# Product order of the second gate/up block, order of key page loads, and place of the first attention scores

## The chip, the cores and the metric

The kernel runs on one core of a Trainium2 chip. The time is device microseconds of that core for one launch. TensorE is called PE here, VectorE DVE, ScalarE ACT, GpSimd POOL, and SyncE SP; SP issues most DMAs.

## The reference

A two-layer decoder runs one step over 1024 prompt positions and 8 sample positions, width 1024, in float32:

```python
# layer 0: S5 mixer, then FFN
x = x + s5_mixer(rmsnorm(x))
x = x + (silu(h @ wg) * (h @ wu)) @ wd          # h = rmsnorm(x), D_FF = 2816
# shared keys and values
k = rope_partial((kv_in @ w_k).reshape(b, l, 8, 2, 64), pos)
v = (kv_in @ w_v).reshape(b, l, 8, 128)
# layer 1: differential attention, then FFN
q = rope_partial((h @ w_q).reshape(b, l, 8, 2, 64), pos)
s = einsum("bqhcd,bkhcd->bhcqk", q, k) * 64 ** -0.5     # causal mask
p = softmax(s); w = p[:, :, 0] - lam * p[:, :, 1]
o = einsum("bhqk,bkhe->bqhe", w, v)
x = x + (rmsnorm(o) * (1 - lam_init)) @ w_o
x = x + swiglu(rmsnorm(x))
```

The 8 samples attend to two cached pages each of 128 keys (`cache_k`) and values (`cache_v`), picked by `page_table`, besides their own new key and value.

## The kernel before

Activations lie transposed, features on 128 partitions, and the 1032 positions are three chunks of 344 columns (n = 0, 1, 2). Each float32 matmul of the projections and FFNs is made of three: high by high, high by low and low by high part, where a tile's high part is its rounding to fp32r and the low part the rest. Weights come in units of 128 x 1024. SP loads unit u into slot u % 4 of `w_raw`, POOL splits it into `w_hi` and `w_lo` (`split`, lines 728 and 731) and raises `w_split`; PE raises `w_used` when a unit is done with. Units 82 to 105 are queries, keys and values; SEG1 is 108.

**Gate/up blocks.** An FFN (f = 0 and 1) has FT = 22 blocks of gate and up weights. A block does 128 hidden features for all three chunks. Chunks 0 and 1 go by a block scheme with seven products (P1 to P7) of sums of the quadrants A11, A12, A21, A22 and of mixed activations, chunk 2 by four plain products (G1, G2, V1, V2). Each product is 4 x 3 matmuls of 344 columns, and PE takes them in the order STEPS, the first block of each FFN in the order STEPS0 (both at the top of the file, printed in the change below). P2 and P3 add into the banks of P1 and P5, P7 and P4 into that of P6. So values in between are taken out as they pass: ACT copies P1 into `tmp[:, 3]` (`first_product`, line 902), raising `st_p1`; DVE makes u2 = P6 + P1 and u3 = (P6 + P7) + P1 in `part`, raising `st_ev`. P2 waits for `st_p1`, P7 and P4 for u2 and u3. `past(B, step)` gives the count of `st_step` after a product, and other engines wait on it, some to write the next block's quadrant into a slot that a product has freed (FREED).

ACT, in block b, does first_product(b) (from b = 1 on), the store of block b - 1, the high halves of the next block's S1, A11, S2, A21, then silu of chunk 0, S3, A12, silu of chunk 2, A22, silu of chunk 1, S4. DVE does u2, the low half of A11, the gate of chunk 0, the low half of A21, u3 and so on (`block`, DVE). POOL makes the sums S1 to S4 and their low halves (`block_sums`). All of these run one behind another in their queues.

**Projections.** Queries, keys and values are 24 tiles in 12 pairs; a pair takes three chunks, so there are 36 steps of 48 matmuls. DVE evicts each step from PSUM into `stage` (line 1564, `kv_evicted` rises by 2), and step s of PE waits for the eviction of step s - 3. ACT stores tiles to DRAM (`kt`, `qt`, `vt`). Behind every second eviction from step 19 on, DVE runs `key_products(b)` for sample b: both key pages (`kpg`) times the sample's query (`qb`), and sums; it waits there for the pages. `kpg` is one buffer, so SP's `load_keys(b)` waits until key_products(b - 1) is done (`d_red`). SP interleaves these loads with unit loads: b = 0 to 3 behind units 101, 103, 105 and 107, b = 4 to 7 among the loads of head 0 and 1.

**Attention.** 64 steps v, 8 per head. `scores(v, x)` writes the scores of half x on PE, DVE takes the negated row maximum (`row_max`), ACT the exponential (`prob`), DVE mixes both halves (`wmix`), PE transposes it (`turn`, line 2605), ACT evicts (`wT`), PE multiplies by the values. Head 0's values are first transposed by `values()` and copied by ACT (`v_rows`, line 1259). `prob` lies in the memory of `act_hi`, which the projections still read.

Of the kernel before, what the change touches and what calls it, by code (L numbers as in the profile page):

```python
# [30 lines left out]
P = 128  # L31
# [3 lines left out]
NS = 8  # L35
# [64 lines left out]


def past(B, step):
    return NSTEP * B + (STEPS if B % FT else STEPS0).index(step) + 1


def build(nc, d):
    ctx = ExitStack()
    with ctx:
# [384 lines left out]
        def _(sp):  # L493
# [124 lines left out]
            def load_keys(b):  # L618
                sp.wait_ge(d_red, b * 2 + 1)
                sp.dma_start(qb[:], d["qrow"][b:b + 1, :].to_broadcast([P, DM])).then_inc(qb_in, 16)  # L620
                for j in range(NPG):
                    page = sp.value_load(ptab[0:1, b * 2 + j:b * 2 + j + 1], min_val=0, max_val=d["n_pages"] - 1)
                    sp.dma_start(kpg[:, j, :], d["cache_k"][ds(page, 1)].rearrange("o p n -> (o p) n")
                                 ).then_inc(kpg_in[j], 16)

            for u in range(SEG1 - 8, SEG1):
                sp.wait_ge(w_split, u - 3)
                load_unit(u)
                if u == SEG1 - 7:
                    sp.wait_ge(kv_roped, 2)  # L630
                    sp.wait_ge(d_qout, 16)
                if u % 2:
                    load_keys((u - SEG1 + 7) // 2)


            k_v = d["kt"].rearrange("a m j t -> a (m j) t")
# [26 lines left out]
            sp.wait_ge(rope_out, 64)  # L663
            for x in range(4):
                sp.wait_ge(kv_out[x], n_qk[x])
            load_keys(4)
            load_key_rows(0, 0)
            load_keys(5)
            load_queries(0, 0, qd_first)
            load_keys(6)  # L670
            load_key_rows(1, 1)
            sp.wait_ge(w_split, SEG1)
            for par in range(2):
                sp.wait_ge(kv_out[par], n_qk[par] + 16)
                load_value_rows(par, par)
            load_keys(NS - 1)
            sp.wait_ge(kv_evicted, 6 * 3 * KT // 2)
            load_queries(1, 1)

# [164 lines left out]
        def _(act):  # L844
# [384 lines left out]
            def rows_of(x):  # L1229
                return x.rearrange("a m j t -> m a j t")  # L1230

            for tt in range(3 * KT):
                if tt == KT - 2:
                    for n in range(NC):
                        act.wait_ge(kv_ready, 3 * KT // 2 - 3 + n + 1)
                        high(2, 4, n * KT, n * KT + KT)
                slot, rot = slots[tt]
                which, m = (rows_of(d["qt"]), rows_of(d["kt"]), d["vt"])[tt // KT], tt % KT
                if not rot:
                    act.wait_ge(kv_evicted, max(6 * (tt // 2) + 6, 12))  # L1240
                    act.dma_start(which[m], stage[:, slot, :]).then_inc(kv_out[slot], 16)
                if m == 2 and tt // KT != 2:
                    act.wait_ge(kv_roped, 1 + tt // KT)
                    for x in range(2):
                        act.dma_start(which[x], roped[:, x, :]).then_inc(rope_out, 16)
                if tt == KT + 2:
                    act.wait_ge(smp_pe, AT_QT)
                    a.activation(qrow[:].rearrange("b c m j -> b m c j"),
                                 pair[3][0:NS, :].rearrange("b (m c j) -> b m c j", m=8, c=HC), ACT.Copy
                                 ).then_inc(d_qrow, 1)  # L1250
                    act.wait_ge(d_qrow, 1)
                    act.dma_start(d["qrow"], qrow[:].rearrange("b c m j -> b (c m j)")).then_inc(d_qout, 16)

            def v_rows():
                act.wait_ge(a_vt, 1)
# [26 lines left out]
            def step(v, h, i):  # L1285
                w = (i + 1) * 64
                at = KT * h + i
                for x in range(2):
                    act.wait_ge(a_max, v * 2 + (x + 1))
                    if v >= 2:  # L1290
                        act.wait_ge(a_mix, v - 1)
                    a.activation(by_key(prob[:, v % 2, x, 0:2 * w]), by_bank(pair[x][:], w), ACT.Exp, bias=nmx[:, v % 2, x:x + 1],
                                 accum_out=sums[:, x, at:at + 1]).then_inc(a_exp, 1)
                if v >= 2:
                    evict(v - 2)
                if v >= 3:
                    out(v - 3)
                if h and v % KT == 2:
                    out_squares(h - 1)
                if v == 53:  # L1300
                    rms(0, 48, 1)
                    act.wait_ge(smp_dve, AT_SSQ)
                    a.activation(oS2[:], oS2[:], ACT.Sqrt, scale=1.0 / P, bias=eps_t[:]).then_inc(smp_act, 1)
                if v == 6:
                    act.wait_ge(smp_dve, AT_S2)
                    a.activation(p2[:], bank[5][:, 0:2 * P + 1], ACT.Exp, bias=dsc[:, 0:1], accum_out=dsc[:, 1:2]
                                 ).then_inc(smp_act, 1)
                if v == 7:
                    act.wait_ge(smp_pe, AT_W)
                    a.activation(wtok[:].rearrange("p a b -> p (a b)"), bank[5][:, 0:192], ACT.Copy).then_inc(smp_act, 1)  # L1310
# [3 lines left out]
                act.wait_ge(on_sum, summed)  # L1314
                a.activation(orst[:, first:last], oss[:, first:last], ACT.Sqrt).then_inc(on_std, 1)

            v_rows()
            attention_steps(act, step)
            evict(62)
            evict(63)  # L1320
# [35 lines left out]
        def _(dve):  # L1356
# [557 lines left out]
            norm_into_blocks(0, 1, 0, 2, lambda n: glu(KT - 2, n), lambda n: glu(KT - 1, n))  # L1914
            ffn(0)
            norm_behind_down(0, 2, 1, 1)
            seen = [0, 0, 0, 0]
            KEY_STEPS = range(19, 19 + 2 * NS, 2)
            for kvq_tile in range(3 * KT):
                p = kvq_tile // 2  # L1920
                if kvq_tile % 2 == 0 and p >= 2:
                    dve.wait_ge(d_smp, kvq_tile - 2)
                    for x in range(2):
                        dve.wait_ge(kv_out[slots[kvq_tile + x][0]], seen[slots[kvq_tile + x][0]])
                    for n in range(NC):
                        dve.wait_ge(kv_ready, 3 * p + n + 1)
                        evict(n, 2 * n, slots[kvq_tile][0], HD ** -0.5 if kvq_tile < KT else 1.0)
                        if kvq_tile == KT - 2:
                            low(2, 4, n * KT, n * KT + KT)
                        if 3 * p + n in KEY_STEPS:  # L1930
                            key_products(KEY_STEPS.index(3 * p + n))
# [25 lines left out]
            c.step(tt(lamt[:, 4:5], lamt[:, 3:4], lamt[:, 2:3], ALU.subtract))  # L1957
            c.step(v_.tensor_scalar(lamt[:, 4:5], lamt[:, 4:5], LAM_INIT, None, ALU.subtract))
            neglam = lamt[:, 4:5]

            def row_max(v, x):
                dve.wait_ge(a_s, v * 2 + (x + 1))
                w = (KT - v % KT) * 64
                v_.tensor_reduce(nmx[:, v % 2, x:x + 1], pair[x].rearrange("p (g n) -> p g n", g=2)[:, :, 0:w], axis=AXY, op=ALU.max,  # L1964
                                 negate=True).then_inc(a_max, 1)

            def out_sums(h):
                dve.wait_ge(a_sq, h + 1)
# [94 lines left out]
            N3 = [P, NS, HC]  # L2063
            tt(newl[:], bc(tmpd[:, 64:72], 2, N3), bc(sel[:], 1, N3), ALU.mult).then_inc(smp_dve, 1)

            row_max(0, 0)
            row_max(0, 1)
            attention_steps(dve, step)
            dve.wait_ge(smp_act, AT_HI)
            tt(act_lo[:, :, SEQ:T].rearrange("p h b -> p b h"), oS[:],  # L2070
# [41 lines left out]
        def _(pe):  # L2112
# [241 lines left out]
            def block(f, b, w, beside):  # L2354
# [19 lines left out]
                        last = t_.matmul(out, wl, rhs[k][0], start=False, stop=k == HK - 1, skip_group_check=True)  # L2374
                    last.then_inc(st_step, 1)

                for name in STEPS if b else STEPS0:
                    if name == "P1":
                        pe.wait_ge(st_lo_a, n4 + 1)
                        if b >= 2:  # L2380
# [138 lines left out]
            ffn(0, 0, first_chunks, 2)  # L2519


            def projections(x, w):

                pe.wait_ge(w_split, U_KVQ + x + 2)
                for n in range(NC):
                    if w:
                        pe.wait_ge(at_lo, 24 * w + 8 * n + 8)
                    pe.wait_ge(kv_evicted, 3 * (x - 2) + 2 * n + 2)
                    pair_of_units(n, U_KVQ + x, kv_ready)

            pe.wait_ge(dn_added, DN0 + 264)
            first_pairs(U_KVQ, 1, kv_evicted, lambda s: 2 * s + 2, kv_ready,
# [2 lines left out]
            for x in range(4, 3 * KT - 2, 2):  # L2535
                projections(x, 2 if x == KT else 0)
                if x == KT:
# [1 line left out]
                    for m in range(KT):  # L2539
                        last = t_.transpose(pair[3][0:NS, m * P:(m + 1) * P], qS[:, m, :], ident[:])  # L2540
                    last.then_inc(smp_pe, 1)
            projections(3 * KT - 2, 0)


            def values():

                pe.wait_ge(hd_in[0], 144)
                for kb in range(KT):
                    last = t_.transpose(pair[2][:, kb * P:(kb + 1) * P], vT[:, 0, kb * P:(kb + 1) * P], ident[:])
                last.then_inc(a_vt, 1)  # L2550

            def scores(v, x):

                h, i = v // KT, KT - 1 - v % KT
                par = h % 2
                if v % KT == 0:
                    pe.wait_ge(hd_in[par], 144 * (h // 2 + 1))
                if v:
                    pe.wait_ge(a_exp, v * 2 + (x - 1))
                w = (i + 1) * 64  # L2560
                for g in range(2):
                    rows = slice(64 * g, 64 * g + 64)
                    ins = mm(bank[2 * x + g][:, 0:w], (qd[par] if h else qd_first)[rows, x, i * P:(i + 1) * P], kh[rows, par, x, 0:w], True, False)
                    if v == 0 and x == 0 and g == 0:
                        ins.then_inc(w_used, 1)
                for g in range(2):
                    rows = slice(64 * g, 64 * g + 64)
                    last = mm(bank[2 * x + g][:, w - 64:w], identb[rows, :], maskb[rows, :], False, True)
                last.then_inc(a_s, 1)
# [97 lines left out]
                mm(bank[5][:, 0:64], ones[:], oS2[:].rearrange("p b h -> p (b h)"), True, True).then_inc(smp_pe, 1)  # L2667


            pe.wait_ge(kv_evicted, 9 * KT - 2)  # L2670
            scores(0, 0)
            scores(0, 1)
            pe.wait_ge(kv_evicted, 9 * KT)
            values()
            attention_steps(pe, step)
# [211 lines left out]
```

## Time and profile before

| | us |
|---|---|
| median of 3 runs | 2431.46 (2429.26 to 2432.09) |
| the profiled execution | 2430.99 |
| its span, first to last instruction | 2429.0 |
| PE busy | 2353.9 (97%) |
| DVE busy | 1508.6 (62%) |
| POOL busy | 843.3 (35%) |
| ACT busy | 750.5 (31%) |
| PE's share of the chain that ended last | 80% |

The first FFN's blocks lie from about 368 to 830 us, query, key and value projections from 1080 to 1360, attention from 1360 to 1620, the second FFN's blocks from about 1700. A timeline row gives start, duration, engine, line, operation, the tile written and the tiles read, and in brackets the idle time before it with what ended it. Busy matmuls overlap: one of 344 columns is written as 0.32 us, and the next starts 0.157 us after it. PEclk is the granted clock of PE in parts of full speed.

### The profile page before, as it was taken

How to read it: one execution, taken by the hardware profiler on the slowest of the kernel's cores; microseconds unless marked ns; L12 is line 12 of the kernel's file. 1: busy time of each engine (PE TensorE's matmuls, PEld its weight loads, DVE VectorE, ACT ScalarE, POOL GpSimd, SP SyncE). 2: the span in 40 equal slices, each digit the busy share in tenths (PEclk: the TensorE clock that was granted, in tenths of full speed). 3: DMA queues.
4: the chain of work that ended last, by engine and by line, in shares of the span. 5: the costliest groups of instructions: out<-in, count | busy, mean ns of one | idle time of the engine just before them, and what ended most of it. 6: DMA issues, size and time to landing. Idle time of an engine off the chain costs nothing.

```text
span 2429.0 us, 40635 instructions
## 1 busy us (share of the span) xinstructions
PE 2353.9 (97%) x16326; PEld 2278.1 (94%) x16326; DVE 1508.6 (62%) x2499; ACT 750.5 (31%) x1440; POOL 843.3 (35%) x557
## 2 busy tenths in 40 slices
PE   7889999999999999999999999999999999999998
PEld 6789999999999999999999766699999999999997
DVE  9993257555555577775524677766755555557766
ACT  4442134333333200031100367753433333320003
POOL 0003325544445443332332000043554444444431
PEclk9999999999999999999999999999999999999999
DMA  3155101221222422212255545210222222242212
GB/s 125 39 138 174 52 18 63 86 71 71 72 76 79 166 93 83 86 53 88 88 175 183 149 141 148 72 39 18 70 79 79 79 71 71 75 159 105 79 62 70
DMA packets 107540, 221.41 MB, mean 91 GB/s; under 512 B 35802, under 2 KB 59866, under 8 KB 107362
## 3 DMA queue, kind: packets, MB, share of 16 engines
q1 hardware_dynamic: 94130, 179.95, 23.2%
q10 hardware_dynamic: 13232, 38.94, 4.3%
q8 instruction: 129, 2.11, 0.3%
q14 instruction: 49, 0.40, 0.1%
HBM read 171.79 MB, written 44.71 MB: 89 GB/s over the span
## 4 chain that ended last, share of the span: by engine, by line
PE 80%; DVE 12%; issue 3%; DMA 2%; ACT 2%; POOL 1%; SPq 0%; DVEq 0%; ACTq 0%; POOLq 0%
PE pair L2116 42%; PE pair L2370 12%; PE pair L2373 12%; PE pair L2374 12%; DMA kpg<-cache_k 1%; PE pair L2605 1%; DVE nmx L1964 1%; DVE act_lo L1441 1%; DVE kpg L1360 1%; DMA zn<-zblk 1%; DVE Vp L1360 1%; DVE acc L1360 1%; DVE Vp L1782 1%; PE pair L2284 1%; DVE wmix L1994 0%
## 5 line engine op out<-in xcount | busy, mean ns | idle before, releaser
L2370 PE MATMUL pair<-act_hi,w_hi 128*128 128x344 f32 x1408 | 449.8, 319 | 3.5 <-DVE act_lo L1441 2.8
L2374 PE MATMUL pair<-act_hi,w_lo 128*128 128x344 f32 x1408 | 450.1, 320 | 0.0
L2373 PE MATMUL pair<-act_lo,w_hi 128*128 128x344 f32 x1408 | 449.9, 320 | 0.0
L2116 PE MATMUL pair<-act_hi,w_hi 128*128 128x344 f32 x1152 | 371.9, 323 | 4.9 <-DVE stage L1564 2.2
L2116 PE MATMUL pair<-act_hi,w_lo 128*128 128x344 f32 x1152 | 368.8, 320 | 0.0
L728 POOL CAST w_hi<-w_raw 128x1024 fp32r<-128x1024 f32 x90 | 115.3, 1282 | 729.6 <-issue 312.8
L2116 PE MATMUL pair<-act_lo,w_hi 128*128 128x344 f32 x1152 | 368.6, 320 | 0.0
L1360 DVE TENSOR_TENSOR X<-X,pair 128x344 f32<-128x344 f32 x528 | 253.2, 508 | 150.5 <-PE pair L2116 150.4
L2116 PE MATMUL pair<-hid_hi,w_hi 128*128 128x344 f32 x1056 | 338.2, 320 | 1.2 <-POOL w_lo L731 1.2
L2116 PE MATMUL pair<-hid_lo,w_hi 128*128 128x344 f32 x1056 | 338.4, 320 | 0.0
L2116 PE MATMUL pair<-hid_hi,w_lo 128*128 128x344 f32 x1056 | 338.0, 320 | 0.0
L2370 PEld LDWEIGHTS pair<-act_hi,w_hi 128*128 128x128 f32 x1408 | 264.9, 188 | 4.7 <-DVE act_lo L1441 2.1
L2374 PEld LDWEIGHTS pair<-act_hi,w_lo 128*128 128x128 f32 x1408 | 264.5, 188 | 0.0
L2373 PEld LDWEIGHTS pair<-act_lo,w_hi 128*128 128x128 f32 x1408 | 264.0, 188 | 0.0
L731 POOL TENSOR_TENSOR w_lo<-w_raw,w_hi 128x1024 fp32r<-128x1024 f32 x90 | 232.0, 2578 | 16.3 <-POOL w_hi L728 16.3
L2116 PEld LDWEIGHTS pair<-act_hi,w_hi 128*128 128x128 f32 x1152 | 217.4, 189 | 6.4 <-DVE stage L1564 2.7
L750 POOL TENSOR_TENSOR w_lo<-w_raw,w_hi 128x512 fp32r<-128x512 f32 x88 | 114.8, 1304 | 304.0 <-ACT w_hi L892 304.0
L2116 PEld LDWEIGHTS pair<-act_lo,w_hi 128*128 128x128 f32 x1152 | 217.1, 188 | 0.3
L2116 PEld LDWEIGHTS pair<-act_hi,w_lo 128*128 128x128 f32 x1152 | 217.3, 189 | 0.0
L1360 DVE TENSOR_TENSOR w_lo<-w_raw,w_hi 128x512 fp32r<-128x512 f32 (+1 forms) x178 | 151.7, 853 | 99.1 <-ACT w_hi L887 98.8
L2116 PEld LDWEIGHTS pair<-hid_hi,w_hi 128*128 128x128 f32 x1056 | 198.7, 188 | 1.6 <-POOL w_lo L731 1.4
L2116 PEld LDWEIGHTS pair<-hid_lo,w_hi 128*128 128x128 f32 x1056 | 198.6, 188 | 0.2
(308 smaller groups left out, 4203.7 us busy)
## 6 DMA issues: line engine op xcount, KB each, us to landing
w_raw<-w SPq DMA_DIRECT2D x180, 512.0 KB, 3.9
hid_raw<-hid SPq DMA_DIRECT2D x20, 1032.0 KB, 5.6
hid<-gate ACTq DMA_DIRECT2D x22, 516.0 KB, 2.7
hid<-gate_odd ACTq DMA_DIRECT2D x22, 516.0 KB, 2.6
kpg<-cache_k SPq DMA_DIRECT2D x16, 512.0 KB, 6.6
vpg<-cache_v SPq DMA_DIRECT2D x16, 512.0 KB, 6.3
qd<-qt SPq DMA_DIRECT2D x28, 256.0 KB, 5.1
ublk<-x_b SPq DMA_DIRECT2D x8, 576.0 KB, 7.7
```

What stands on the lines that cost most here:

```text
L728: g.tensor_copy(w_hi[:, r, :], w_raw[:, r, :]).then_inc(w_hi_done, 1)
L731: g.tensor_tensor(w_lo[:, r, :], w_raw[:, r, :], w_hi[:, r, :].bitcast(F32), ALU.subtract).then_inc(w_split, 1)
L750: g.tensor_tensor(lo, src, hi.bitcast(F32), ALU.subtract).then_inc(st_lo_s, 1)
L1360: return v_.tensor_tensor(out, a, b, op)
L1441: v_.scalar_tensor_tensor(act_lo[:, k, cs(n)], X[:, k, cs(n)], gains[:, g, k:k + 1], act_hi[:, k, cs(n)].bitcast(F32), ALU.mult, ALU.subtr ...
L1782: c.add(v_.tensor_tensor_scan(row, decay[:, q * PP + pp, NW - 1:NW].to_broadcast([P, NB]), row, 0.0, ALU.mult, ALU.add))
L1964: v_.tensor_reduce(nmx[:, v % 2, x:x + 1], pair[x].rearrange("p (g n) -> p g n", g=2)[:, :, 0:w], axis=AXY, op=ALU.max, negate=True).then_ ...
L2116: return t_.matmul(out, lhsT, rhs, start=start, stop=stop)
L2284: t_.matmul(bank[at + g2][:, y * BW + c0:(y + 1) * BW], Gx[rows, pi, 1:NW, :].rearrange("p n h -> p (n h)"), state[rows], start=y == 0 and ...
L2370: ins = t_.matmul(out, wh, rhs[k][0], start=first and k == 0, stop=False, skip_group_check=True)
L2373: t_.matmul(out, wh, rhs[k][1], start=False, stop=False, skip_group_check=True)
L2374: last = t_.matmul(out, wl, rhs[k][0], start=False, stop=k == HK - 1, skip_group_check=True)
```

## The change

Three edits. (1) Block 1 of each FFN takes the order STEPS0, in `past` and on PE. (2) SP loads the key pages of b = 0 and 1 behind unit 101, b = 2 and 3 behind unit 103, b = 4 behind unit 105 and none behind 107; the pages of b = 7 are loaded ahead of head 0's and 1's value rows, not behind them. (3) The first scores are put on PE between the two halves of the last value step (n = 2, behind its first 24 matmuls). DVE takes their two row maxima ahead of that step's eviction. ACT waits for the end of the projections before the first exponential; it issues the last two `vt` stores and copies head 0's values behind the two exponentials of v = 0, where both stood ahead of attention. The increment of `w_used` moves from the first score matmul to the first transpose of `values()`.

```diff
-    return NSTEP * B + (STEPS if B % FT else STEPS0).index(step) + 1
+    return NSTEP * B + (STEPS if B % FT > 1 else STEPS0).index(step) + 1
...
 STEPS = ("P1", "P5", "P6", "G1", "V1", "P2", "P7", "G2", "V2", "P4", "P3")
 STEPS0 = ("P1", "P5", "P2", "P6", "G1", "V1", "P7", "G2", "V2", "P4", "P3")
...
-                if u % 2:
-                    load_keys((u - SEG1 + 7) // 2)
+                for b in {SEG1 - 7: (0, 1), SEG1 - 5: (2, 3), SEG1 - 3: (4,)}.get(u, ()):
+                    load_keys(b)
...
-            load_keys(4)
             load_key_rows(0, 0)
             load_keys(5)
             load_queries(0, 0, qd_first)
             load_keys(6)
             load_key_rows(1, 1)
+            load_keys(NS - 1)
             sp.wait_ge(w_split, SEG1)
             for par in range(2):
                 sp.wait_ge(kv_out[par], n_qk[par] + 16)
                 load_value_rows(par, par)
-            load_keys(NS - 1)
...
-            for tt in range(3 * KT):
+            for tt in range(3 * KT - 2):
...
+            def last_values():
+                for tt in (3 * KT - 2, 3 * KT - 1):
+                    act.wait_ge(kv_evicted, 9 * KT)
+                    act.dma_start(d["vt"][tt % KT], stage[:, slots[tt][0], :]).then_inc(kv_out[slots[tt][0]], 16)
...
+                    if v == 0 and x == 0:
+                        act.wait_ge(kv_ready, 3 * (3 * KT // 2))
                     a.activation(by_key(prob[:, v % 2, x, 0:2 * w]), by_bank(pair[x][:], w), ACT.Exp, bias=nmx[:, v % 2, x:x + 1],
                                  accum_out=sums[:, x, at:at + 1]).then_inc(a_exp, 1)
+                if v == 0:
+                    last_values()
+                    v_rows()
...
-            v_rows()
             attention_steps(act, step)
...
                     for n in range(NC):
+                        if kvq_tile == 3 * KT - 2 and n == NC - 1:
+                            row_max(0, 0)
+                            row_max(0, 1)
                         dve.wait_ge(kv_ready, 3 * p + n + 1)
...
-            row_max(0, 0)
-            row_max(0, 1)
             attention_steps(dve, step)
...
-                for name in STEPS if b else STEPS0:
+                for name in STEPS if b > 1 else STEPS0:
...
-                    pair_of_units(n, U_KVQ + x, kv_ready)
+                    pair_of_units(n, U_KVQ + x, kv_ready, beside)
...
                     last = t_.transpose(pair[2][:, kb * P:(kb + 1) * P], vT[:, 0, kb * P:(kb + 1) * P], ident[:])
+                    if kb == 0:
+                        last.then_inc(w_used, 1)
...
-            pe.wait_ge(kv_evicted, 9 * KT - 2)
-            scores(0, 0)
-            scores(0, 1)
+            def first_scores():
+                pe.wait_ge(kv_evicted, 9 * KT - 2)
+                scores(0, 0)
+                scores(0, 1)
+
+            projections(3 * KT - 2, 0, {(NC - 1, 0): first_scores})
             pe.wait_ge(kv_evicted, 9 * KT)
             values()
```

## Rows read from the trace of the kernel before

**Rows 1.** the page's busy times, share of the span and instructions of the engines
```profile
PE 2353.9 (97%) x16326; PEld 2278.1 (94%) x16326; DVE 1508.6 (62%) x2499; ACT 750.5 (31%) x1440; POOL 843.3 (35%) x557
```

**Rows 2.** waits of PE: line, releaser, us in total, times, longest
```profile
PE pair L2370 <- DVE part L1360: 3.0, 2, 1.5
...
PE pair L2116 <- DVE stage L1564: 2.4, 3, 1.9
```

**Rows 3.** PE's timeline, first FFN: start, us, engine, line, operation [idle <-releaser]
```profile
370.12 0.40 PE L2370 MATMUL pair<-act_hi,w_hi 128*128 128x344 f32 x1 [0.46 <-ACT tmp L907]
...
396.10 0.32 PE L2370 MATMUL pair<-mixed,w_hi 128*128 128x344 f32 x1
...
403.66 0.32 PE L2370 MATMUL pair<-mixed,w_hi 128*128 128x344 f32 x1
...
410.99 0.42 PE L2370 MATMUL pair<-mixed,w_hi 128*128 128x344 f32 x1 [1.50 <-DVE part L1360]
```

**Rows 4.** DVE's timeline, first FFN, end of block 0 and within block 1
```profile
395.15 0.50 DVE L1360 TENSOR_TENSOR tmp<-pair,R 128x344 f32<-128x344 f32 x1
...
399.57 0.52 DVE L1360 TENSOR_TENSOR gate<-gate,R 128x344 f32<-128x344 f32 x1
...
409.16 1.35 DVE L1360 TENSOR_TENSOR w_lo<-w_raw,w_hi 128x512 fp32r<-128x512 f32 x1 [2.00 <-ACT w_hi L887]
```

**Rows 5.** PE's timeline, second FFN, block 1
```profile
1743.12 0.42 PE L2370 MATMUL pair<-mixed,w_hi 128*128 128x344 f32 x1 [1.50 <-DVE part L1360]
```

**Rows 6.** ACT's timeline, first FFN and (the last row) second FFN
```profile
369.52 0.45 ACT L907 ACTIVATE tmp<-pair 128x344 f32<-128x344 f32 x1
...
400.12 0.49 ACT L916 ACTIVATE gate<-gate 128x344 f32<-128x344 f32 x1 [5.39 <-DVE gate L1360]
...
401.03 0.44 ACT L907 ACTIVATE tmp<-pair 128x344 f32<-128x344 f32 x1
...
1733.16 0.44 ACT L907 ACTIVATE tmp<-pair 128x344 f32<-128x344 f32 x1
```

**Rows 7.** PE's timeline, two of the four idle times of the opening
```profile
42.19 3.62 PE L2116 MATMUL pair<-ublk,RT 128*64 128x128 f32 x32 [4.13 <-DVE ublk L1360]
...
198.78 0.42 PE L2116 MATMUL pair<-act_hi,w_hi 128*128 128x344 f32 x1 [2.15 <-DVE act_lo L1360]
```

**Rows 8.** stretches: us, busy us of each engine, PEclk, DMA share, GB/s
```profile
198.60:203.60 5.00, 4.82 (x21) 4.82 (x22) 1.81 (x5) 0.54 (x2) 0.00 (x0) 0.66 1.05 389
...
1304.40:1312.00 7.60, 5.71 (x36) 5.58 (x36) 3.08 (x7) 0.00 (x0) 1.18 (x2) 1.00 0.68 225
...
1365.60:1375.60 10.00, 9.27 (x44) 4.46 (x44) 7.51 (x11) 6.12 (x11) 0.00 (x0) 0.66 0.39 109
```

**Rows 9.** PE's timeline, value projections
```profile
1306.42 0.42 PE L2116 MATMUL pair<-act_hi,w_hi 128*128 128x344 f32 x1 [1.89 <-DVE stage L1564]
```

**Rows 10.** DVE's timeline, pages of b = 3
```profile
1300.65 1.23 DVE L1360 TENSOR_TENSOR kpg<-kpg,qb 128x1024 f32<-128x1024 f32 x1 [14.14 <-DMA kpg<-cache_k]
```

**Rows 11.** SP's timeline, DMA issues of the key, value and weight loads
```profile
1266.86 4.26 SPq L616 DMA_DIRECT2D w_raw<-w  x2
...
1289.49 4.26 SPq L616 DMA_DIRECT2D w_raw<-w  x2
...
1341.36 1.62 SPq L655 DMA_DIRECT2D vT<-vt  x2
```

**Rows 12.** POOL's timeline, unit 104 of the weights
```profile
1310.64 1.04 POOL L728 CAST w_hi<-w_raw 128x1024 fp32r<-128x1024 f32 x1 [17.26 <-PE pair L2116]
```

**Rows 13.** PE's timeline, start of attention
```profile
1360.22 1.13 PE L2116 MATMUL pair<-kh,qd_first 64*128 64x512 f32 x4 [0.19 <-DVE stage L1564]
...
1365.59 1.02 PE L2116 MATMUL pair<-kh,qd_first 64*128 64x448 f32 x4 [2.21 <-ACT prob L1292]
...
1375.70 0.95 PE L2605 MATMUL pair<-ident,wmix 128*128 128x128 f32 x7 [0.17 <-ACT wT L1266]
```

**Rows 14.** ACT's timeline, start of attention
```profile
1363.41 1.02 ACT L1259 ACTIVATE vtok<-pair 128x1024 f32<-128x1024 f32 x1 [137.36 <-PE pair L2549]
```

More of the change, by code:

```diff
@@ L1916, in _, with row_max @@
             norm_behind_down(0, 2, 1, 1)
+            def row_max(v, x):
+                dve.wait_ge(a_s, v * 2 + (x + 1))
+                w = (KT - v % KT) * 64
+                v_.tensor_reduce(nmx[:, v % 2, x:x + 1], pair[x].rearrange("p (g n) -> p g n", g=2)[:, :, 0:w], axis=AXY, op=ALU.max,
+                                 negate=True).then_inc(a_max, 1)
             seen = [0, 0, 0, 0]
@@ L1959, in _ @@
             neglam = lamt[:, 4:5]
[L1961 to L1965, printed above, removed]
             def out_sums(h):
@@ L2519, in _, with projections @@
             ffn(0, 0, first_chunks, 2)
-            def projections(x, w):
+            def projections(x, w, beside={}):
                 pe.wait_ge(w_split, U_KVQ + x + 2)
@@ L2541, in _ @@
                     last.then_inc(smp_pe, 1)
-            projections(3 * KT - 2, 0)
             def values():
@@ L2562, in scores @@
                     rows = slice(64 * g, 64 * g + 64)
-                    ins = mm(bank[2 * x + g][:, 0:w], (qd[par] if h else qd_first)[rows, x, i * P:(i + 1) * P], kh[rows, par, x, 0:w], True, False)
-                    if v == 0 and x == 0 and g == 0:
-                        ins.then_inc(w_used, 1)
+                    mm(bank[2 * x + g][:, 0:w], (qd[par] if h else qd_first)[rows, x, i * P:(i + 1) * P], kh[rows, par, x, 0:w], True, False)
                 for g in range(2):
```

## The prediction

> **What bounds the kernel now.** I read the page's busy shares first: TensorE (PE) is busy for 2353.9 of a span of 2429.0 us, 97%, [rows 1], so 75 us of idle time and the clock are all that a change of order can touch. Next comes the table of PE's waits, which names what each idle time ended on; two entries belong to the places touched here: "DVE part", 3.0 us in 2 waits, and "DVE stage", 2.4 us in 3 [rows 2]. I then found each of them in PE's timeline, and for each asked behind what its releaser had stood in its own engine's queue. That last step gives nearly every number below.
>
> **Second gate/up block.** A block is 11 products of 12 matmuls. Their starts show the pitch: in block 1, P6 is the 3rd and starts at 396.10; P7 is the 7th and starts at 403.66 [rows 3], so four products take 7.56 us and one takes 1.89. P2, the 6th, starts one product before P7, at 401.8. P4, the 10th, should start at 409.33 and starts at 410.99 with 1.50 idle before it: it waits for u3 (the tile `part`), which stood on DVE behind the low half of the next block's A21, 1.35 us from 409.16 [rows 4]. With 0.1 for the slower first matmul this costs 1.8 us, and once more in the second FFN, where the same idle time stands at 1743.12 [rows 5].
>
> The new order makes P2 the third product. P2 adds into the bank in which P1 lies, so it waits on st_p1, which ACT raises when it has copied P1 to tmp. ACT takes this copy up as the first step of block 1, in queue order behind the last silu of block 0 and the high half of S4. The silu sat idle 5.39 us for DVE's scaled gate and starts at 400.12; the copy runs from 401.03 to 401.47 [rows 6]. DVE scales that gate from 399.57 to 400.09 [rows 4]; its operations follow one another without idle time from 395.15 to there, and all of them are block 0's, so none moves when block 1's products are reordered. In the old order the copy arrives 0.3 us before P2 asks for it. In the new one P2 asks at 396.10 and starts 0.15 after the copy, as the first block's P2 did (ACT copy there 369.52 for 0.45, PE at 370.12 [rows 3, 6]): at 401.62, so 5.52 us of waiting, 5.6 with the slow first matmul. Everything behind it on PE (P6, G1, V1, P7, and so on) is held, since PE takes its products in order. The stall at P4 goes: P4 then starts at about 415, and u3 follows P7 at 411 and the A21 half, whose slot V1 frees at 409.2; both are there by 412. Net 5.6 - 1.8 = 3.8 us. The second FFN has the same picture (copy at 1733.16, P4 at 1743.12 [rows 5, 6], both 332.1 us after their like in the first), so 7.6 us in both. Block 2 then starts on a DVE that is less behind than before, so nothing is given back or added there.
>
> **What the clock adds.** An idle PE of this length has a price of its own. Idle times of 4.13, 2.95, 3.38 and 2.15 us stand in the opening (the longest and the shortest are shown), and behind each of the four the mean clock of 5 us is 0.66 [rows 7, 8]. The granted clock has two levels, 1.00 and 0.50 (2.4 and 1.2 GHz), so 0.66 over 5 us is 3.4 us at half, in which 1.7 us of work is lost. Behind 1.89 us amid dense matmuls it stayed at 1.00 [rows 8, 9]. 5.5 us is longer than all of the four, so I take 1.7 us a time, 3.4 for two. The bounds a time are 0 (the 1.89) and 3.4 (the attention start, 0.66 over 10 us [rows 8]).
> The Trainium skill, "TensorE: Matmul & The Clock Gate", section "HAM oscillation — how this bites in real kernels", prices the clock after such waits at about 1.67 us at half speed each, so 0.83 lost. The trace shows twice that, so by the Trainium skill's figure the result would be 1.7 us smaller; the sum goes by the trace.
>
> **Key page loads.** DVE runs key_products(b) right after every second eviction and holds the next evictions behind it. It waited 14.14 us for the pages of b = 3, which landed at 1300.6 [rows 10]; they were asked for only behind the pair of w_raw loads of 1289.49 and 4.26 us, for which SP had waited on POOL [rows 11]. The evictions behind those products came late and PE lost 1.89 us at 1306.42 [rows 9]; the other 0.5 of the 2.4 us in the table are two more such waits of this stretch. With 0.1 us for the slower restart that is 2.5 us. The new order asks for b = 1, 2, 3 as soon as the products before are done. Replayed with 7.55 us for an eviction step and 4.9 for key_products (two products of 1.23 and two sums of as much): b = 1 at 1244, 2 at 1258, 3 at 1273, 4 at 1288, 5 at 1303, 6 at 1318, 7 at 1333, each 9 us or more before DVE wants it, against the 7 us that pages 3 took from being asked for to 1300.6. So the 2.5 us go whole. What pays: SP waits for key_products(0) and (2) with unit loads behind it. Unit 104's load moves from 1266.86 to about 1276 and lands by 1282 or so, but POOL splits it at 1310.64 [rows 11, 12]: free, with 28 us of cover. Key rows and queries of head 0 land earlier; value rows wait for the split of unit 107 as before. They are needed earlier too, at about 1353.7, and SP issued them at 1341.36 [rows 11]; in the new run at 1339. 14 us cover a landing of 7.
>
> **First scores.** They cost 2.06 us of PE (from 1360.22 to 1362.28 [rows 13]) wherever they stand. Now PE ends the last value product at 1359.87, runs them, transposes the values (1.1), and idles 2.21 us until 1365.59 for exp, while ACT copies vtok first, from 1363.41, and only then takes exp [rows 13, 14]. In the new order the maxima are found beside the last 24 matmuls (3.8 us against 2.35). With E the end of those matmuls: exp(0,0) can start at E + 0.05, exp(0,1) ends at E + 2.5; the last eviction ends at E + 1.0, values() at E + 2.1, scores of v = 1 from there to E + 4. ACT then issues two vt stores (0.6 each) and copies vtok (1.0), and so starts exp(1,0) at E + 4.8, ends it at E + 5.9 and exp(1,1) at E + 7; scores of v = 2 end at E + 8, the first turn at E + 9, and its eviction (1.0) lets the second turn start at E + 11. Before, it started at 1375.70 [rows 13], 15.8 after the end of the value product, or 13.8 without the scores. So 2.8 us if PE keeps its clock; now 6.8 us there are at half [rows 8]. The new chain still has about 1 and 2 us of idle in it, so I expect the clock to fall there too; moved onto matmuls that follow one another closely, a half clock takes back 1.4. I take 2.2, between 1.4 and 2.8; the low end if all goes wrong is -1 (stores and vtok ahead of exp(1,0), nothing gained).
>
> **The sum.** 7.6 + 3.4 - 2.5 - 2.2 = +6.3 us. Against the profiled execution, 2430.99 us, that is 2437.3; against the median of the runs, 2431.46, it is 2437.8, which I give. A measurement of this kernel tells about 0.2% from no change, 4.9 us.
>
> **Rivals.**
> (a) The stalls come but the clock stays at full speed through them. For it: the 1.89 us at 1304.5 left it alone. Against: four longer ones, all shorter than 5.5, did not. +2.9 us, 2434.4.
> By the Trainium skill's 0.83 a time the result would be +4.6, 2436.1, which is still within 0.2%.
> (b) P2 has no wait to speak of, because P1's copy comes sooner than I read; then the change keeps all its gains: -3.6 - 2.5 - 2.2 = -8.3 us, 2423.2. It decides from where the copy stands: at 396.1 or before there is no stall, and at 397.9 it costs what P4's cost. For it only that the old stall at P4 would go. Against it: silu, S4's half and copy stand one behind another on ACT, and the silu's releaser is DVE at 400.09.
> (c) The stalls and the clock loss come, and the gains don't: keys are late in another way (loads crowded with key rows and vt stores), or ACT's stores and vtok hold exp(1,0). +11.0 less some 1 us of gains, +10, 2441.5.
> (d) The clock is down for twice as long each time, as in the attention start: 6.8 for 3.4, +9.7, 2441.2.
>
> **How the numbers follow.** Forecast 0.60 (its own range 2435.5 to 2440), (a) 0.17, (b) 0.07, (c) 0.10, (d) 0.06. Slower by over 0.2% holds (c), (d) and most of the forecast, which lies only 1.4 us above the bound: 0.70. Within 0.2%: (a) and the forecast's low end, 0.22. Faster: 0.08. The range runs from 2433.5, under (a), to 2442.5, over (c) and (d); (b) is left out.
>
> **What the new profile would show.** Among PE's waits: two of some 5.3 us at a matmul of L2370 on act_hi released by "ACT tmp", near 401.6 and 1732; "DVE part" gone; the clock at 0.50 for about 3 us behind both. No "DVE stage" wait between 1290 and 1350, and key DMAs no longer idling DVE for 14 us. Exp of v = 0 starting within 0.1 us of the end of the last value product. I am wrong if P2 of block 1 starts before 400, or if the copy of P1 stands elsewhere on ACT than behind that silu.

## The result and the profile after

| | before | changed |
|---|---|---|
| median | 2431.08 us | 2436.07 us |
| range, runs | 2425.87 to 2435.82, 20 | 2433.25 to 2438.82, 20 |
| ratio | | 1.0021, 95% interval 1.0014 to 1.0027 |
| the profiled execution | 2430.99 | 2436.00 |
| its span | 2429.0 | 2434.2 |

The changed kernel is 5.0 us slower (3.4 to 6.6 by the interval). PE runs the same 16326 matmuls as in [rows 1], so what came is idle time or clock. First the page of the changed kernel, part 1:

```profile
PE 2354.5 (97%) x16326; PEld 2280.8 (94%) x16326; DVE 1504.6 (62%) x2499; ACT 752.5 (31%) x1440; POOL 839.3 (34%) x557
```

Its table of PE's waits (line, releaser, us in total, times, longest):

```profile
PE pair L2379 <- ACT tmp L906: 11.4, 4, 5.3
...
PE pair L2556 <- DVE stage L1572: 1.0, 1, 1.0
```

The same table of DVE's waits, for the key pages:

```profile
DVE kpg L1368 <- DMA kpg<-cache_k: 1.6, 1, 1.6
```

Both entries of [rows 2] are gone: no wait on `part`, none on `stage` between projections. In their place stand 11.4 us on ACT's copy of P1, two of the four waits 5.3 long, and 1.0 us on the last eviction ahead of values(). DVE waits for key pages 1.6 us in all, where before it waited 55.6 us in nine waits, the longest of them the 14.14 of [rows 10].

The product order: PE's timeline of the changed kernel (start, us, engine, line, operation, in brackets the idle time and what ended it) at P2 of block 1 in both FFNs.

```profile
399.98 0.62 PE L2379 MATMUL pair<-act_hi,w_hi 128*128 128x344 f32 x1 [5.32 <-ACT tmp L906]
...
1732.90 0.62 PE L2379 MATMUL pair<-act_hi,w_hi 128*128 128x344 f32 x1 [5.32 <-ACT tmp L906]
```

ACT's timeline in the first of them:

```profile
398.48 0.49 ACT L915 ACTIVATE gate<-gate 128x344 f32<-128x344 f32 x1 [5.37 <-DVE gate L1368]
...
399.40 0.44 ACT L906 ACTIVATE tmp<-pair 128x344 f32<-128x344 f32 x1
```

This is [rows 6] again, all of it 1.6 us earlier since the opening ran that much faster in this execution: the silu starts when DVE's gate comes, the copy 0.9 behind it, and P2 0.14 after the copy's end. P1 of block 1 starts at 390.72 on PE, so P2, 24 matmuls of 0.157 behind it, was due at 394.50 and came 5.48 us late. Before, the first idle time of block 1 was 1.50 at P4 [rows 3, 5]. Then the clock, by stretches of 8 us that begin with P2 (start and end, length in us, busy us of PE, PEld, DVE, ACT, POOL, PEclk, DMA share, GB/s):

```profile
399.98:407.98 8.00, 8.00 (x41) 8.00 (x42) 0.52 (x1) 1.16 (x2) 4.71 (x4) 0.79 0.59 197
...
1732.90:1740.90 8.00, 8.00 (x36) 8.00 (x37) 0.52 (x1) 0.63 (x1) 4.71 (x4) 0.69 0.59 197
```

A mean of 0.79 over 8 us with the levels 1.00 and 0.50 is 3.4 us at half, so 1.7 lost; 0.69 is 5.0 at half, 2.5 lost.

The start of attention on PE, against [rows 13]:

```profile
1357.20 1.13 PE L2125 MATMUL pair<-kh,qd_first 64*128 64x512 f32 x4
...
1364.34 1.09 PE L2556 MATMUL pair<-ident,vT 128*128 128x128 f32 x8 [1.03 <-DVE stage L1572]
...
1373.92 0.96 PE L2612 MATMUL pair<-ident,wmix 128*128 128x128 f32 x7 [0.17 <-ACT wT L1270]
```

And on ACT, against [rows 14]:

```profile
1363.41 1.11 ACT L1298 ACTIVATE prob<-pair,nmx 128x1024 f32<-128x1024 f32 x1 [134.23 <-PE pair L2125]
...
1365.60 1.02 ACT L1263 ACTIVATE vtok<-pair 128x1024 f32<-128x1024 f32 x1
...
1367.58 1.01 ACT L1298 ACTIVATE prob<-pair,nmx 128x896 f32<-128x896 f32 x1 [0.95 <-DVE nmx L1928]
```

PE ends the last value product at 1363.31 (1.03 before the transposes). ACT's first exponential starts 0.1 us later and the copy into vtok (the row of 1365.60) now stands behind two of them. The second turn (1373.92) starts 10.6 us after the value product; before, 13.6 without the scores' 2.06.

Put together from starts in the two profiled executions, by stretch (changed less before): up to P2 of the first block 370.12 to 368.44, -1.7; from there to the eviction of step 18 in the projections (1229.23 and 1232.92), +5.4, where 3.8 of waiting and 1.7 of clock are 5.5; from there to the end of the value product less the scores, -2.5; from there to the second turn, -3.0; the rest of attention up to P2 of the second FFN's first block (1702.64 and 1701.84), +1.0; the rest, +6.0, against 3.8 and 2.5. The sum is +5.2, the difference of the spans. The -1.7 and the +1.0 lie in code that is the same in both kernels, and such code differs from one execution to another. The stretch of attention behind the second turn took 324.9 us in the five of the study's twelve profiles in which the granted clock stayed at 1.00 from there on, and 326.3 to 327.9 in the seven in which it was at half once or more. So the +1.0 isn't put down to the edits.

### The profile page after: what moved, and what is told of

Read it like the earlier page. It is cut to its first block, busy times and chain, and to the rows that moved or that the text cites. A ratio compares the mean times of both kernels' runs of the same rounds, so it can differ in the third digit from the quotient of the medians.

```text
span 2434.2 us, 40635 instructions
## 1 busy us (share of the span) xinstructions
PE 2354.5 (97%) x16326; PEld 2280.8 (94%) x16326; DVE 1504.6 (62%) x2499; ACT 752.5 (31%) x1440; POOL 839.3 (34%) x557
## 4 chain that ended last, share of the span: by engine, by line
PE 83%; DVE 11%; issue 2%; ACT 1%; DMA 1%; POOL 0%; SPq 0%; DVEq 0%; ACTq 0%; POOLq 0%
PE pair L2125 45%; PE pair L2379 12%; PE pair L2382 12%; PE pair L2383 12%; PE pair L2612 1%; DVE nmx L1928 1%; DVE act_lo L1449 1%; DVE Vp L1368 1%; DMA zn<-zblk 1%; DVE wmix L2005 1%; DVE acc L1368 1%; DVE Vp L1790 1%; PE pair L2293 1%; DVE act_lo L1402 0%; DVE G_im L1368 0%
## 5 line engine op out<-in xcount | busy, mean ns | idle before, releaser
L2379 PE MATMUL pair<-act_hi,w_hi 128*128 128x344 f32 x1408 | 451.5, 321 | 14.3 <-ACT tmp L906 11.4
L1368 DVE TENSOR_TENSOR w_lo<-w_raw,w_hi 128x512 fp32r<-128x512 f32 (+1 forms) x178 | 145.9, 821 | 87.2 <-ACT w_hi L886 87.2
```

The costliest lines, as they stand in the source:

```text
L1368: return v_.tensor_tensor(out, a, b, op)
L2379: ins = t_.matmul(out, wh, rhs[k][0], start=first and k == 0, stop=False, skip_group_check=True)
```

## Experiments

Ratios are against the kernel before on the same chip (its median there 2430.3 to 2430.8 us); 0.001 is 2.4 us.

**The product order alone.** The kernel before with the two lines of edit (1):

```diff
-    return NSTEP * B + (STEPS if B % FT else STEPS0).index(step) + 1
+    return NSTEP * B + (STEPS if B % FT > 1 else STEPS0).index(step) + 1
...
-                for name in STEPS if b else STEPS0:
+                for name in STEPS if b > 1 else STEPS0:
```

> The kernel before with only the product order of block 1 changed. Copy theory (P2 as third product waits for ACT's copy of P1, and the idle time costs clock): +3.8 us of waiting and about 1.7 of clock in each FFN, +11 us, 2442; two waits of 5.3 us released by ACT tmp. Rival (the order costs little, and what the changed kernel lost stands elsewhere, in keys or scores): +3 us or less.

Measured: 2442.73 us, ratio 1.0045 (1.0032 to 1.0058), +10.9 us (7.8 to 14.1). PE's timeline of this kernel at P2 of block 1:

```profile
402.32 0.62 PE L2370 MATMUL pair<-act_hi,w_hi 128*128 128x344 f32 x1 [5.33 <-ACT tmp L907]
...
1740.48 0.63 PE L2370 MATMUL pair<-act_hi,w_hi 128*128 128x344 f32 x1 [5.34 <-ACT tmp L907]
```

The 8 us from there (columns as above):

```profile
402.30:410.30 8.00, 7.98 (x33) 8.00 (x34) 0.52 (x1) 0.63 (x1) 4.72 (x4) 0.61 0.55 197
...
1740.50:1748.50 8.00, 8.00 (x34) 8.00 (x35) 0.52 (x1) 0.63 (x1) 4.68 (x4) 0.63 0.53 197
```

0.61 and 0.63 over 8 us are 6.2 and 5.9 us at half, so 3.1 and 3.0 us lost. The rival falls: the order alone costs more than the whole change.

**Key loads and first scores, without the order.** The changed kernel with edit (1) undone.

> The changed kernel with block 1 back in the old order; key loads and first scores as changed. Copy theory: the gains alone, -2.5 and -2.2 to -3.2, together about -5 us, 2426; the two 1.5 us waits on DVE part are back and the 5.3 us ones gone. Rival: no gain, within 1 us of before, since the early part of attention gives it back later.

Measured: 2424.05 us, 0.9969 (0.9958 to 0.9980), -7.5 us. More than forecast, and 10.9 - 7.5 = +3.4 against the +5.0 of the whole, within the intervals: edit (1) and the other two show no effect on each other. By its profile the stretch from the value product to the second turn is 10.6 us as in the changed kernel.

**Key loads alone, twice.** The kernel before with the `load_keys` lines of the change, nothing else.

> The kernel before with only the order of SP's key page loads changed. Theory: both waits on DVE stage inside the projections go, the DVE wait of 14 us for pages too, -2.5 us. Rival: attention's start takes it back, 0.

Measured: 2424.81 us, 0.9977 (0.9967 to 0.9987), -5.6 us. PE's waits on `stage` are gone, and DVE's for pages nearly so. Its table of DVE's waits:

```profile
DVE kpg L1359 <- DMA kpg<-cache_k: 1.4, 1, 1.4
```

That was twice what the waits of [rows 2] give, so I ran it again on another chip ("the run above" is the kernel before with u3 made first, shown further below):

> The keys-only kernel a second time, on the chip of the run above. If DVE's waits for pages cost PE 2.4 to 3.7 us of idle time, as the traces with the old loads show, and no clock, the gain is 2.5 to 4 us, and the 5.6 measured before was the upper end of its interval. If late pages cost more than the traces show, it is 5 to 6 us again.

Measured: 2426.59 us, 0.9982 (0.9972 to 0.9992), -4.4 us. The traces with the old loads show a part of the reason. PE's waits on `stage` inside the projections in the order-only kernel, which has the loads of before:

```profile
PE pair L2116 <- DVE stage L1564: 3.7, 3, 2.1
```

And in the scores-only kernel below, which has them too:

```profile
PE pair L2126 <- DVE stage L1573: 3.7, 3, 2.0
```

The execution that I had sized the term on had 2.2 there in two waits; three of the five traces with the old loads have 3.3 to 3.7 in three, the fifth has 2.1 in two. So the term was sized on a mild execution. In the fifth, the kernel before with u3 made first, the clock adds to it. PE's timeline there, and the 8 us behind:

```profile
1304.36 0.43 PE L2118 MATMUL pair<-act_hi,w_hi 128*128 128x344 f32 x1 [1.82 <-DVE stage L1566]
...
1304.36:1312.36 8.00, 8.00 (x41) 8.00 (x42) 1.32 (x5) 0.00 (x0) 2.06 (x2) 0.79 0.88 287
```

0.79 over 8 us is 3.4 us at half, 1.7 lost. From the first matmul of step 19 to the end of the value product PE takes 128.4 us in both profiles of the keys-only kernel; with the old loads and the scores in their old place it takes 131.1 (before), 132.9 (order alone) and 132.6 (u3 first). So late pages cost 2.7, 4.5 and 4.2 us in these three. Both measured gains, 4.4 (1.9 to 6.8) and 5.6 (3.2 to 8.0), hold such a cost within their intervals, and nothing needs another cause.

**First scores alone.** Edit (3) on the kernel before, with the old key loads.

> The changed kernel with the old product order and the old key loads; only the first scores, their maxima and the two ACT moves are changed. Theory: -2.2 to -3.2 us if step 34 is evicted in time; but with late keys DVE evicts step 34 only with step 35's predecessor, after key_products(7) ending near 1359.2, and the first scores, now wanted 6 us earlier, wait for it: PE would stand some 4 to 5 us in the middle of the last value step. Then this edit alone is no gain or +1 to +2, and needs the key loads. Rival: it gains the same 2 to 3 us alone.

Measured: 2432.67 us, 1.0008 (1.0000 to 1.0017), +2 us (0 to 4). DVE's timeline of this kernel around step 34:

```profile
1355.91 1.22 DVE L1369 TENSOR_TENSOR kpg<-kpg,qb 128x1024 f32<-128x1024 f32 x1 [6.61 <-DMA kpg<-cache_k]
...
1360.71 0.93 DVE L1573 SCALAR_TENSOR_TENSOR stage<-pair,R 128x344 f32<-128x344 f32 x2
```

PE's timeline, first scores:

```profile
1361.69 2.08 PE L2126 MATMUL pair<-kh,qd_first 64*128 64x512 f32 x4 [4.18 <-DVE stage L1573]
```

The 8 us from there:

```profile
1361.69:1369.69 8.00, 8.00 (x35) 5.39 (x36) 2.45 (x2) 0.00 (x0) 0.00 (x0) 0.69 0.01 2
```

DVE has the pages of b = 7 only at 1355.91, DVE evicts step 34 only at 1360.71, and the scores in the middle of step 35 wait 4.18 us for it; then the clock is at half for 5.0 us (0.69 over 8). What follows is as fast as in the changed kernel (values to second turn 9.6 us). So edit (3) alone gains nothing, and with edit (2), which brings the pages early, its 4.18 us of waiting is gone. What it adds to edit (2) shows in the profiles alone, as 3.0 us: by the times, both together lie 1.9 and 3.1 us below the two keys-only results, which the intervals don't tell from nothing.

**Scores alone, with the values' copy first.** The scores-only kernel with ACT's stores and `v_rows` ahead of attention again:

```diff
-                if v == 0:
-                    last_values()
-                    v_rows()
...
+            last_values()
+            v_rows()
             attention_steps(act, step)
```

> As the scores-only kernel, but ACT issues the last two stores and copies head 0's values ahead of the first exponential, as before the change. Theory: moving the scores pays only if ACT can start exp at the end of the value product; with the copy first it starts about 2.2 us later, so +1 to +2 us against the scores-only kernel. Rival: the order on ACT does not matter, same time.

Measured: 2438.83 us, 1.0034 (1.0022 to 1.0046), 6 us over the scores-only kernel (3 to 10 by both intervals), where 1 to 2 were expected. ACT's timeline of this kernel:

```profile
1373.48 1.02 ACT L1264 ACTIVATE vtok<-pair 128x1024 f32<-128x1024 f32 x1 [146.94 <-PE pair L2556]
...
1374.41 1.11 ACT L1299 ACTIVATE prob<-pair,nmx 128x1024 f32<-128x1024 f32 x1
```

PE's at the scores of v = 1, and the 10 us from there:

```profile
1375.66 1.87 PE L2125 MATMUL pair<-kh,qd_first 64*128 64x448 f32 x4 [2.21 <-ACT prob L1299]
...
1375.66:1385.66 10.00, 9.39 (x36) 4.68 (x38) 6.84 (x10) 5.56 (x11) 0.00 (x0) 0.52 0.48 140
```

Values to second turn takes 14.2 us in place of 9.6, so 4.6 of the 6 stand there. The wait of 2.21 is back as in [rows 13], and behind it the clock is at half for nearly all of 10 us: these scores take 1.87 us, where those of [rows 13] took 1.02. So the new place of the scores gains nothing without the new order on ACT. The new order on ACT with the scores in their old place was not run, so how much of the 3.0 us it would bring alone is not shown. I had counted 2.2 us for the later exponential and missed that the scores of v = 1 and their maxima then stand behind it too.

**The copy ahead.** The changed kernel, with ACT's copy of P1 of block 1 moved:

```diff
                 if b:
-                    first_product(B)
+                    if b > 1:
+                        first_product(B)
                     store_hidden(B - 1)
...
+                if b == 0:
+                    first_product(B + 1)
                 silu(B, 1)
                 if more:
                     slot_high(f, b + 1, "S4")
```

> The changed kernel, but ACT copies P1 of block 1 ahead of block 0's last silu and the high half of S4, not behind them. Copy theory: the copy can then run as soon as DVE is done with the old one (U0 of block 0, about 397.4), so P2 waits about 1.8 us in place of 5.3 and the clock mostly stays up: 3.5 + 1.7 to 2.1 us less in each FFN, -10 to -11 us against the changed kernel, 2426. If the store of S4's half or silu, now a little later, becomes late, a part of it comes back. Rival (P2 waits for something else, as A12's low half): the wait stays at 5.3 us.

Measured: 2425.23 us, 0.9982 (0.9974 to 0.9991), -4.4 us against before and -9.5 against the changed kernel, for which -10 to -11 were expected. ACT's timeline of this kernel, the copy of P1:

```profile
396.31 0.46 ACT L906 ACTIVATE tmp<-pair 128x344 f32<-128x344 f32 x1 [2.76 <-DVE tmp L1371]
```

PE's, P2 of block 1:

```profile
396.91 0.40 PE L2382 MATMUL pair<-act_hi,w_hi 128*128 128x344 f32 x1 [1.81 <-ACT tmp L906]
```

The 8 us from there:

```profile
396.90:404.90 8.00, 7.99 (x51) 8.00 (x52) 3.72 (x7) 2.17 (x4) 3.78 (x3) 1.00 0.45 151
```

The same P2 as third product now waits 1.81 us: the wait went where the copy went. It is now released by DVE's last use of tmp. The clock stays at 1.00 behind it. With the copy ahead block 1 takes 22.8 us in the new order, and 22.5 in the old one with its 1.50 at P4.

**A filler for the clock.** The changed kernel with G1 of block 1 made twice more, in vain, into its own bank ahead of P2, 24 matmuls or 3.8 us:

```diff
+                    if name == "P2" and b == 1:
+                        pe.wait_ge(st_ev, n8 - 8 + 2)
+                        for k in [k for _ in range(2) for k in range(HK)]:
...
+                            t_.matmul(cg, wh, rh2, start=k == 0, stop=False, skip_group_check=True)
+                            t_.matmul(cg, wh, rl2, start=False, stop=False, skip_group_check=True)
+                            t_.matmul(cg, wl, rh2, start=False, stop=k == HK - 1, skip_group_check=True)
```

> The changed kernel with 24 more matmuls (G1 of block 1 made twice in vain into its own bank, 3.8 us) ahead of P2 in block 1: the wait for the copy is the same in sum, but PE is busy in most of it. Clock theory: the idle time falls to about 1.6 us, the granted clock stays at full speed behind it, and the kernel is 1.7 to 2.5 us faster per FFN than the changed one, -3.4 to -4.2 us, though it does more work. Rival (the half clock behind the stall costs nothing or does not come from the idle time): same time as the changed kernel, or slower.

Measured: 2430.04 us, 1.0000 (0.9991 to 1.0009), 5.1 us faster than the changed kernel for 48 matmuls more. PE's timeline of this kernel, P2 of block 1:

```profile
400.08 0.40 PE L2379 MATMUL pair<-act_hi,w_hi 128*128 128x344 f32 x1 [1.57 <-ACT tmp L906]
```

The 8 us behind P2 in both FFNs:

```profile
400.08:408.08 8.00, 8.00 (x51) 8.00 (x52) 1.64 (x3) 1.95 (x4) 5.57 (x5) 1.00 0.57 201
...
1729.80:1737.80 8.00, 7.97 (x51) 8.00 (x52) 1.63 (x3) 1.92 (x4) 5.56 (x5) 1.00 0.58 199
```

P2 starts where it did, idle time is 1.57, and the clock stays at 1.00. So the clock cost of the two stalls is about 5.1 us by the times (2.4 to 7.8 by both intervals). The traces price it more closely. From the first matmul of block 1 to the first of block 2 PE takes, in us:

| kernel | first FFN | second FFN |
|---|---|---|
| before | 22.54 | 22.54 |
| changed | 27.85 | 28.60 |
| order alone | 29.11 | 29.06 |
| copy ahead | 22.83 | 22.82 |
| filler | 26.35 | 26.34 |
| u3 first (both kernels below) | 20.77 | 20.77 |

The filler's block has the whole stall and no half clock, so the waiting costs 3.8 us a time over before, as forecast. What the others have beyond 26.35 is the clock: 1.5 and 2.3 us in the changed kernel, 2.8 and 2.7 with the order alone. Both blocks of the latter are together 13.1 us longer than before, which the 10.9 measured (7.8 to 14.1) hold. The next block takes 20.77 us in all of these but the last, and 20.85 to 20.91 there.

**The old stall removed.** In block 1 DVE makes u3 and the scaled chunk 1 ahead of the low half of A21; product order as before. Once on the kernel before, and once with key loads and scores as changed.

```diff
-                if more and b:
+                if more and b > 1:
                     slot_low(f, b + 1, "A21")
                 dve.wait_ge(st_step, past(B, "P7"))
...
                 tt(U[:, 1, :], U[:, 1, :], R[:, cs(1)], ALU.mult).then_inc(st_scaled, 1)
+                if b == 1:
+                    slot_low(f, b + 1, "A21")
```

> The kernel before with one edit: in block 1 DVE makes u3 and the scaled chunk 1 ahead of the low half of A21. Theory: the two waits of 1.5 us at P4 cost 1.8 us each and nothing else, so -3.6 us. Rival: the blocks behind take the time up (DVE is as late in block 2), 0 to -1 us.

> Key loads and first scores as changed, block 1 in the old order, and in block 1 DVE makes u3 and the scaled chunk 1 ahead of the low half of A21. Theory that the old wait at P4 was u3 in queue order behind A21: both waits on DVE part go, -3.6 us on top of the gains, about 2422 to 2423. Rival (u3 is late for P7's own sake, or the moved A21 half becomes late for someone): -5 us as without the swap.

Measured: 2428.08 us, 0.9990 (0.9981 to 0.9999), -2.4 us for the one; 2421.07 us, 0.9961 (0.9948 to 0.9973), -9.5 us for the other. DVE's timeline in the second:

```profile
406.94 0.50 DVE L1368 TENSOR_TENSOR part<-pair,tmp 128x344 f32<-128x344 f32 x1
...
409.02 1.38 DVE L1368 TENSOR_TENSOR w_lo<-w_raw,w_hi 128x512 fp32r<-128x512 f32 x1 [0.49 <-ACT w_hi L886]
```

u3 (the row of `part`) is made 2.1 us ahead of the A21 half. Neither kernel has a wait on `part` left. So the old wait was queue order on DVE, as read from [rows 3, 4]. Its size is as I counted: by the table above block 1 is 1.77 us shorter, and block 2 takes back 0.08 to 0.14. The 2.4 measured (0.2 to 4.6) hold the 3.4 that this makes for two. With the gains of edits (2) and (3) this kernel has the lowest median of the study (six runs, 2416.77 to 2424.66); it is faster than both before and changed. That it is also faster than the same kernel without u3 first, -9.5 against -7.5, the intervals don't show.

## Why the prediction came out as it did

**P2's wait: right, to a tenth.** Forecast 5.52 us of waiting at P2 in both FFNs from the copy's place in ACT's queue; P2 came 5.48 late, with 5.32 of idle time, 0.14 after the copy. (The prediction's "332.1 us after their like in the first" is 1332.1 by its own rows; nothing hangs on it. Its sign of being wrong, P2 before 400, was met by a hair at 399.98, but only since the opening had run 1.6 us faster: the copy stood behind the silu as said.) The experiments with the order alone and with the copy ahead show both halves of it: the order brings the stall, the copy's place sets its size. The stall at P4 went, as said, and block 2 gave nothing back: 20.77 us in both kernels.

**The clock: right in kind, somewhat small in size.** Forecast was 3.4 us for two, 1.7 a time, sized on idle times of 2.15 to 4.13 us. By the table of block lengths the changed kernel's profile has 3.8 for two, the order-alone kernel's 5.5; the filler says 5.1, with 3.4 inside its interval. Together with the waiting, the two blocks took 11.4 us more in the changed kernel's profile, for a forecast of 11.0. By the Trainium skill, "TensorE: Matmul & The Clock Gate", section "HAM oscillation — how this bites in real kernels", which gives about 1.67 us at half speed a wait, the estimate was 0.83 a time; all four stalls here cost more. Rival (a), no clock loss, falls by the filler; rival (d), twice the loss, came near in the order-alone kernel (3.0 and 3.1 of 3.4 by the clock). Its bound was misread: before, the clock was at half for 6.8 us at the start of attention, but of that stretch at least 3.4 us cost nothing, as the first scores below show.

**Key loads: right in mechanism, too small.** The replayed times held to about 2 us: DVE found the pages of b = 1 to 7 ready and waited 1.6 us for those of b = 0. In two other profiles with the new loads it waited for two and for three, at most 2.2 us each, and PE had no wait on `stage` between projections in any; no unit load behind them held up PE. The term of 2.5 us was read from one execution with a mild case of the stall, and 0.19 of it was the wait before the first scores [rows 13], which is not one of these; 4.4 and 5.6 were measured, 2.7 to 4.5 by the traces.

**First scores: between.** 2.2 forecast, 3.0 by the profile. The chain came as counted, second turn at E + 10.6 for E + 11. The deduction of 0.6 for a clock at half was wrong: in all six kernels with the scores and ACT as changed, the clock stayed at 1.00 from values to second turn, and the stretch took 9.6 us; in all five with the old arrangement it fell there, and the stretch took 13.2 to 13.5 us, whether the mean clock was 0.74 or 0.87. So 3.4 us more at half made it no longer there; what the other 3.4 cost isn't shown, and in the new arrangement there was no half clock to take anything back. I did not say that the scores need the key loads; I found it when writing what to expect of the scores alone.

**The sum.** Forecast 7.6 + 3.4 - 2.5 - 2.2 = +6.3. In the two profiles it was 11.4 for the two blocks, -2.5 and -3.0 for the gains, and -0.7 for code that is the same in both: +5.2. By the experiments it is 7.6 + 5.1 - 7.5 = +5.2, measured +5.0; there the 7.6 is from the traces, and the interval of either other term is some 2.7 us wide to each side. Both the clock and the gains came out larger than forecast, one on each side, by 1.7 and 2.8 in these medians, so that their errors covered each other. The likeliest case, its sign and its place were right; that the total came within 1.3 us is partly luck. Rivals (b) and (c) fall: P2 waits in full, and both gains came.

## What to carry to other kernels

Before an order that pays in one iteration is given to the next, find for each moved step who releases it and behind what that work stands in its own engine's queue: here the same order costs 0.5 us in block 0 and 5.3 in block 1, since the copy stands behind a late silu. Price an idle PE by idle time and clock together, and size a term that depends on DMA timing, or on the clock behind a short wait, on more than one execution. An edit that wants a result earlier (the scores) can need the edit that makes it early (the key loads): test them apart and together.

## What the runs showed of the hardware

All four stalls of 5.3 us amid dense matmuls brought the granted clock to half, for 3.4 to 6.2 us of work behind them, and so did 4.18 us in the scores-only kernel. Shorter waits went either way: 1.57, 1.81, 1.89 and 2.07 us left it at full speed, and 1.82 us in the kernel before with u3 first brought it to half. One and the same matmul of the opening shows that the length of the wait alone did not decide. First the kernel with key loads and scores, then the kernel before with u3 first:

```profile
200.83 0.43 PE L2125 MATMUL pair<-act_hi,w_hi 128*128 128x344 f32 x1 [2.65 <-DVE act_lo L1368]
...
200.83:205.83 5.00, 5.00 (x32) 5.00 (x33) 1.18 (x4) 0.46 (x1) 0.00 (x0) 1.00 1.06 391
...
198.41 0.42 PE L2118 MATMUL pair<-act_hi,w_hi 128*128 128x344 f32 x1 [1.78 <-DVE act_lo L1360]
...
198.41:203.41 5.00, 5.00 (x22) 5.00 (x23) 1.80 (x5) 0.46 (x1) 0.00 (x0) 0.66 1.06 388
```

2.65 us of idle time left the clock at 1.00, and 1.78 brought it to half for 3.4 of the next 5 us. So the price of a wait of about 2 us is read from several executions, not from one. Work in vain on PE during a wait can pay: 3.8 us of it in each of the two stalls took 5.1 us off the kernel (2.4 to 7.8).
